# Softmax inverses written out by VectorE and transposed, in place of products with a broadcast column

**Profile.** One profiled execution on the slowest core, in us unless ns is written; L12 is line 12 of the kernel. 1 busy time (PEld: TensorE's weight loads), 2 busy tenths in 40 slices (PEclk: granted clock), 3 DMA queues, 4 the chain that ended last, 5 costly groups with the idle time before them and its releaser, 6 DMA issues.

```text
span 1566.9 us, 22639 instructions
## 1 busy us (share of the span) xinstructions
PE 1455.3 (93%) x8683; PEld 811.5 (52%) x8683; DVE 625.3 (40%) x1257; ACT 327.2 (21%) x681; POOL 192.0 (12%) x257
## 2 busy tenths in 40 slices
PE   6999999599999999999889899995999999999897
PEld 5644654455555555554445676453555554555453
DVE  4488331433333333333324455124333333333333
ACT  1230420012112112111211365100211211211120
POOL 2424200100010010000003400001001001000100
PEclk9999999799999999999999999997999999999999
DMA  8210341588999999999900240527699999999994
GB/s 317 88 47 0 112 188 54 230 328 364 420 420 419 420 420 419 421 419 420 403 16 1 85 136 1 215 93 283 275 420 420 420 419 421 420 420 421 420 421 185
DMA packets 82151, 446.70 MB, mean 285 GB/s; under 512 B 20338, under 2 KB 21394, under 8 KB 32944
## 3 DMA queue, kind: packets, MB, share of 16 engines
q1 hardware_dynamic: 76976, 437.54, 68.5%
q0 software_dynamic: 5120, 8.41, 1.5%
HBM read 448.01 MB, written 6.29 MB: 290 GB/s over the span
## 4 chain that ended last, share of the span: by engine, by line
PE 87%; DVE 5%; issue 3%; POOL 2%; ACT 1%; DMA 1%; SPq 0%; DVEq 0%; POOLq 0%; ACTq 0%
PE ps L1366 29%; PE ps L1424 15%; PE ps L1113 13%; PE ps L1388 10%; PE ps L1190 5%; PE ps L1126 4%; PE ps L1343 2%; PE ps L1149 2%; PE ps L1136 2%; DVE x_res L998 2%; PE ps L1376 1%; PE ps L1103 1%; PE ps L1308 1%; POOL head_ss L445 1%; POOL ring L459 1%
## 5 line engine op out<-in xcount | busy, mean ns | idle before, releaser
L1366 PE MATMUL ps<-ring,buf 128*64 128x256 f32 x3904 | 451.6, 384 | 1.7 <-DVE buf L972 1.7
L1366 PEld LDWEIGHTS ps<-ring,buf 128*64 128x64 f32 x3904 | 282.1, 138 | 155.6 <-issue 32.6
L1424 PE MATMUL ps<-ring,buf 128*64 128x512 f32 x1024 | 228.5, 599 | 27.7 <-issue 27.5
L1113 PE MATMUL ps<-w_mix,buf 128*128 128x512 f32 (+3 forms) x704 | 248.2, 513 | 0.0
L1388 PE MATMUL ps<-buf 128*128 128x512 bf16 x768 | 191.2, 386 | 9.7 <-DVE x_res L998 6.0
L1113 PEld LDWEIGHTS ps<-w_mix,buf 128*128 128x128 f32 x704 | 133.8, 192 | 108.9 <-issue 91.2
L998 DVE TENSOR_TENSOR x_res<-x_res,ps 128x512 f32<-128x512 f32 x256 | 170.8, 687 | 40.7 <-PE ps L1388 39.8
L1424 PEld LDWEIGHTS ps<-ring,buf 128*64 128x64 f32 x1024 | 79.9, 138 | 154.0 <-issue 152.5
L982 DVE TENSOR_TENSOR buf<-buf,ps 128x256 f32<-128x256 f32 x64 | 27.0, 421 | 318.4 <-PE ps L1366 318.4
L1388 PEld LDWEIGHTS ps<-buf 128*128 128x128 bf16 x768 | 60.8, 98 | 122.8 <-DVE x_res L998 47.3
L1012 DVE SCALAR_TENSOR_TENSOR buf<-ps,gate_now,buf 128x512 f32<-128x512 f32 x64 | 48.0, 751 | 161.4 <-ACT buf L705 161.4
(11 more groups left out here) (153 smaller groups left out, 1089.1 us busy)
## 6 DMA issues: line engine op xcount, KB each, us to landing
ring<-in_w_down_dram SPq DMA_DIRECT2D x64, 2048.0 KB, 18.4
ring<-in_w_up_dram SPq DMA_DIRECT2D x62, 2048.0 KB, 24.8
ring<-in_w_gate_dram SPq DMA_DIRECT2D x60, 2048.0 KB, 23.4
w_mix<-in_w_out_dram SPq DMA_DIRECT2D x2, 4096.0 KB, 13.7
w_mix<-in_w_gate_dram SPq DMA_DIRECT2D x4, 2048.0 KB, 13.0
ring<-in_w_in_dram SPq DMA_DIRECT2D x1, 6144.0 KB, 27.0
w_mix<-in_w_in_dram SPq DMA_DIRECT2D x3, 2048.0 KB, 26.5
xn_dram<-buf SPq DMA_DIRECT2D x8, 512.0 KB, 2.6
```

The source lines that it names most:

```text
L1113: last = T.matmul(out, src[:, c, cols], w[:, c, lo:hi], start=c == 0, stop=c == CHUNKS - 1)
L1366: last = T.matmul(ps[CAP * hf:CAP * hf + CAP, 1 + part, 0:256], x_c, w[:, c, 256 * hf:256 * hf + 256], start=c == 0, stop=c == CHUNKS - 1)
L1424: last = T.matmul(ps[CAP * u:CAP * u + CAP, 4 + hf, :], h_c, w[u][:, c, 512 * hf:512 * hf + 512], start=c == 0, stop=c == 3)
```

**Old kernel.**

| what | value |
|---|---|
| time, median of 3 runs | 1568.91 us (1568.69 to 1569.51) |
| time of the profiled execution | 1568.69 us |
| its span in the profile | 1566.9 us |
| TensorE busy, share of the span | 93% |
| VectorE busy, share of the span | 40% |
| TensorE on the chain that ended last | 87% |
| attention of layer 1, TensorE chain | 898.4 to 990.3 us |
| that chain, one pair's step with 128, 256, 384, 512 keys | about 1.4, 2.1, 2.9, 3.8 us |
| VectorE's copy (L833) of 128 and of 512 elements a partition | 0.29 and 0.69 us |

**Task.**

```python
def dsa_attention(q, k, v, iq, ik, iw):
...
        logits = jnp.where(valid[:, :, None, :], logits, -jnp.inf)
        p = jax.nn.softmax(logits, axis=-1).astype(vs.dtype)
        return jnp.einsum('bqhj,bqjd->bqhd', p, vs)
...
def dilated_attention(q, k, v):
...
            lse = jax.nn.logsumexp(logits, axis=-1, keepdims=True)
            p = jnp.exp(logits - lse).astype(vs.dtype)
            outs.append(jnp.einsum('bqkgj,bqjkd->bqkgd', p, vs).astype(jnp.float32))
            lses.append(lse)
        wts = jax.nn.softmax(jnp.stack(lses), axis=0)
        return jnp.sum(wts * jnp.stack(outs), axis=0).astype(q.dtype)
```

**Patch.** The reciprocal reads each of the 8 sums of a group 64 times, by a broadcast, and writes 8 x 64 = 512 columns into a new buffer `inv_denom`, which lies in scratch memory that attention doesn't use otherwise. There is one such buffer, so the reciprocal of a group waits until TensorE has read the group before. TensorE then makes four 128x128 transposes of it, where it made eight products of the identity with a broadcast column. The scratch memory is later overwritten by expert weights, and their load now waits for the last of these transposes, not for the last product with the values.

```diff
+        inv_denom = part(scratch, 9728, 8 * HEAD)
...
-                        sp.wait_ge(M[l].pv_done, M[l].base["pv_done"] + TILES * (DSA_HEADS if l == 0 else DIL_HEADS) // 2)
+                        sp.wait_ge(M[l].spread_ps, M[l].base["spread_ps"] + TILES * (DSA_HEADS if l == 0 else DIL_HEADS) // 8)
...
                             dve.wait_ge(m.exp_done, m.base["exp_done"] + 2 * e + 2)
-                            V.reciprocal(denom[:, g % 2, :], denom[:, g % 2, :]).then_inc(m.inv_done, 1)
+                            if g:
+                                dve.wait_ge(m.spread_ps, m.base["spread_ps"] + g)
+                            V.reciprocal(heads_of(inv_denom), over(denom[:, g % 2, :], HEAD)).then_inc(m.inv_done, 1)
...
                             for c in range(4):
-                                for u in range(2):
-                                    last = T.matmul(ps[HEAD * u:HEAD * u + HEAD, 7, PARTS * c:PARTS * c + PARTS],
-                                                    denom[:, g % 2, 2 * c + u:2 * c + u + 1].broadcast_to([PARTS, HEAD]), ident, start=True, stop=True)
+                                last = T.transpose(ps[:, 7, PARTS * c:PARTS * c + PARTS], inv_denom[:, PARTS * c:PARTS * c + PARTS], ident)
                             last.then_inc(m.spread_ps, 1)
```

**Forecast.** TensorE was taken to set the pace in both attention stages. Stalls behind the reciprocal, some 6 us in layer 1 and 3 in layer 0, less 5.2 us saved by transposes, gave about +4 us: 1573 us, range 1564 to 1583.

**Effect.** Slower: a run takes 1.5% more time than it did.

| | before | after |
|---|---|---|
| time, median of 4 runs | 1569.21 us (1568.69 to 1569.76) | 1593.01 us (1590.82 to 1594.06) |
| time of the profiled execution | 1568.69 us | 1592.67 us |
| its span | 1566.9 us | 1590.8 us |

The ratio is 1.0153, 95% interval 1.0137 to 1.0169: the change made the kernel 23.8 us slower.

The account below looks back on a forecast made before the run.

Parts of the forecast that it names:

- the reciprocal's rate: VectorE in attention: 4.8 ns an element, read from 4 and 8 elements, so 2.6 us for 512.
- the room: Attention: 1.39 us from reciprocal's start to value products at 128 keys; stall 1.5 us there, none at 512.
- The transposes' gain: End of each attention group on TensorE: 0.44 us replaces 0.87, saving 5.2 us in all, which later stages keep.
- The load's later wait: Weight load into the scratch memory: its changed wait moves it by under a microsecond and costs nothing.
- The strongest way to the other side: VectorE in attention: reciprocal streams like a copy, 0.69 us for 512, giving 1564 us; chance of faster by over 0.2%: 0.22.

**Why the prediction was wrong.**

The forecast was slower, 1573 us (1564 to 1583), by +4 us; the kernel took 1593.01 us, +23.8 us. The direction was right, and so was the main mechanism, TensorE waiting behind a long reciprocal; the size was six times too small, because three steps of the sum failed: the reciprocal's rate, the room it has, and the clock.

The main cause: VectorE's reciprocal over 512 elements takes 3.35 us in place of 0.20, and TensorE waits behind it in each of the 12 groups. With that reciprocal alone added to the kernel before, and its result unused, the kernel took 1597.46 us against 1568.42; with the reciprocal back at 8 elements and a 0.43 us copy making the 512 columns, all else of the change kept, it took 1568.3 us.

- **The transposes' gain.** Forecast: four transposes instead of eight products take 5.2 us off TensorE's path. In attention that holds: with the narrow reciprocal and the copy, attention took 134.4 us instead of 139.4. The spread itself fell only from 0.87 to 0.59 us at full clock, not to the 0.44 us forecast, but the score products behind it fell too, from 1.49 to 1.29 us at 384 keys. **What failed** is the step that later stages keep the gain: that kernel took 1568.3 us in all, beside 1568.42 us before, and what lies outside attention took 3 to 5 us more in both traces. Why stays open.
- **The reciprocal's rate, mis-sized.** Forecast: 4.8 ns an element from 178 ns for 4 elements and 197 ns for 8, so 2.6 us for 512. The runs have 1747 ns for 256 and 3347 ns for 512: 6.25 ns an element (1600 / 256), and so also from 8 to 256 (1550 / 248). The two small sizes lie too near the fixed part to give a rate. That it is far from a copy's rate was right. The Trainium skill, "VectorE: DVE Perf Modes", in its walkthrough of the 8-slice pipeline, says that the reciprocal runs as an iterative divide with a repeat count of 8. The trace agrees that it doesn't stream, at 6.25 ns an element against 427 ns for a whole copy of 512; the count itself it doesn't show. The broadcast isn't to blame, as that copy reads by the same one.
- **The room, taken to the wrong consumer.** Forecast: the copy behind the reciprocal must be done when the value products start, 1.39 us after the reciprocal's start at 128 keys. But TensorE's transposes of the next pair write the bank that this copy empties, and they stood 0.96 us after that start. At 512 keys this room was 3.15 us and not a step of 3.8. With 3.35 us and the copy against that room the stall in layer 1 was 2.5 and 2.4 us at 128 keys (forecast 1.5), 2.1 and 1.8 at 256 (1.0), 1.5 and 1.2 at 384 (0.3). At 512 keys, where none was forecast, it was 0.9 us in one group, and in the last group the waits that the kernel before already has grew by 0.8 us. TensorE's idle time in attention rose by 6.1 us in layer 0 (forecast 3) and by 13.1 us in layer 1 (forecast 6).
- **The clock, missing from the sum.** TensorE was busy 137.7 us in attention, and 129.6 us in the kernel with the same TensorE work but without the stalls: 8.1 us lost to slower running. The granted clock explains most of it: 0.97 and 0.93 in the two stages against 1.00 and 0.97 make some 6.5 us (an estimate: each stage's length times what its clock lacks to 1.00). Both kernels start layer 1's attention at a granted clock of 0.50 over the first 2.2 us, so that part is no difference between them. In the first group of layer 1 the granted clock was 1.00 over the 2.3 us ahead of a halt of 2.52 us and 0.78 for the 7.6 us after it, a mix of 1.2 and 2.4 GHz; after other halts, one of 2.08 us among them, it stayed at 1.00. The Trainium skill, "TensorE: Matmul & The Clock Gate", Part 1, says that the clock gate opens or closes with how busy the array has been recently. By that rule a halt can cost again after it ends, and the traces agree here (0.78 and 0.63 after the first two stalls of layer 1, 1.00 right ahead of each).
- **The load's later wait.** Forecast: no cost. With that wait kept, and the stalls gone, layer 0's experts end 560.4 and 561.7 us after its attention, beside 561.5 and 560.8 us in the kernel before, so it holds for layer 0. In layer 1 the program ends 577.6 and 576.7 us after attention, beside 576.7 and 576.9 us.

The sum as measured, from one trace of each: stalls +19.2 us, slower running +8.1, less work in the spread -4.9, the rest of the program +1.6: 23.9 us between the spans.

The strongest way to the other side was that a wide reciprocal streams like a copy, for 1564 us. It doesn't; and even with a wide write that is cheap the time was 1568.3 us.

An attempt to give the wide reciprocal more room, by putting it behind the copy, took 1593.47 us, no less: TensorE then waited 11.0 us in layer 1 for the reciprocal itself, ahead of the spreading transposes. Cut into halves of 1.75 us, each with a room of its own, it took 1578.05 us at the same VectorE work, with 11.8 us of idle time on TensorE in attention instead of 24.0.

**What to carry to other kernels.**

Invert first and broadcast afterwards: 8 reciprocals and a copy to 512 columns take 0.62 us here, 512 reciprocals 3.35 us. When a longer instruction goes ahead of something that a saturated engine waits for, find the first instruction of that engine which needs it, one that reuses a buffer included, and measure the room to that one; an engine that is 40% busy can still have under a microsecond there. A rate read from two small sizes is mostly fixed cost: give it a wide range.

**What the runs showed of the hardware that was not expected.**

- A float32 reciprocal on VectorE takes 6.25 ns for each element of a partition: 1747 ns for 256, 3347 ns for 512.
- A copy from SBUF to SBUF of 512 float32 columns with a broadcast source took 427 ns; the copy of 512 from PSUM took 692 ns.
- After halts of TensorE of 2.52 and 2.38 us its granted clock was 0.78 over 7.6 us and 0.63 over 4.5 us; after one of 1.78 us it was 0.68 over 3 us, after one of 2.08 us 1.00. Slower running is 8.1 us of the loss in attention, and the lower clock explains some 6.5 of them (an estimate).
- Four transposes behind products with 64 columns of weights took 0.59 us where four behind full-width products took 0.44; the full-width products behind the transposes got shorter by 0.2 us.
- A gain of 5 us in attention, on the chain that ended last, was given back outside attention in both traces taken. Why stays open; a lower granted clock at the passage between the layers (0.81 and 0.86 against 0.91 and 0.95) is a part of it that the traces show, but the changed kernel has 0.91 there too.
